# A hybrid conformer/Mamba-2 block on eight cores: 2 MB units in the mix stage of the weight ring, and four small changes around it

## The chip, the cores and the metric

The kernel runs on all 8 cores of one Trainium2 chip, and every core runs the same program on its own 32 positions. The time is the device time of one execution, in microseconds, of the slowest core. Engine names in the rows are PE (TensorE matmul), PEld (TensorE weight load), DVE (VectorE), ACT (ScalarE), POOL (GpSimd) and SP (SyncE, which issues nearly all DMAs here).

## What is computed

One layer over 256 positions of width 2048, in float32:

```python
h = rmsnorm(x, norm_mix_pre)
c_a, c_g, z, xbc, dt_raw = split(h @ w_in)
u = silu(layernorm(causal_depthwise_conv31(c_a * sigmoid(c_g))))       # 1024 channels
xs, bm, cm = split(silu(causal_conv4(xbc)))                            # 1024 + 512 + 512
y = ssd_chunked(xs, softplus(dt_raw + bias), -exp(a_log), bm, cm) + xs * d
y = group_rmsnorm(y * silu(z)) * ssd_norm_w                            # 4 groups
x = x + rmsnorm(concat[u, y] @ w_out, norm_mix_post)
h = rmsnorm(x, norm_ffn_pre)
x = x + rmsnorm((silu(h @ w_gate) * (h @ w_up)) @ w_down, norm_ffn_post)
```

The weights are 200 MB, and each core needs all of them for its 32 positions.

## The kernel before

**Split.** Each core owns 32 rows (OWN) and gets a window of all positions up to its last one, padded to 256 rows, because the SSD part needs the x and B columns of every earlier position. The whole weight stream passes through every core.

**The ring.** Weights come through one SBUF ring of 8 slots of 2 MB (`ring`, SLOTS, STEP = 4096 floats a partition). `stream` lists the units in the order of use. A unit is WIDE (4 MB, 32 KB a partition) or STEP (2 MB, 16 KB a partition). A WIDE unit takes two neighbouring slots that begin at an even one, and is brought by two transfers, one with the even partitions and one with the odd (`slice(q, P, 2)`), so that each is 64 rows of 32 KB. A STEP unit is one transfer of 128 rows of 16 KB. Where a WIDE unit would begin at an odd slot, that slot is passed over (`turn += turn % 2 if wide else 0`), and stays unused for the lap.

**Who sets the order.** SyncE (L304 to L318) issues the loads of x and of the dt weights, and then all 102 transfers of the ring in order. Ahead of transfer t it waits for two things: that transfer t-3 has landed (FLIGHT = 3, L311; the rows put this wait down to L314), and that the units that lay in its slots have been multiplied (L313, `must_be_free`). TensorE waits for all parts of a unit, multiplies it, and counts `multiplied` up with the last product of the unit.

**The mix stage.** MIX_ORDER is written out by hand. "block" units (2 MB) hold two blocks of 128 columns each for B and xs, multiplied over the whole window of 256 positions (L802, 32 products a unit). "glu" units (4 MB, four of them) and the one "c" unit (4 MB) are multiplied for 64 positions, "z" units (4 MB, two) for 32. The order is block 0, block 1, glu 0, glu 1, block 2, block 3, glu 2, glu 3, c, block 4, z 0, z 1, block 5. PE goes through each WIDE unit in two halves (MIX_STEPS) and counts it free after the second. With slots: these 20 transfers, a passed-over slot ahead of z 0 (it would begin at turn 15 and begins at 16) and another ahead of w_out.

**Around it.** x is squared on ACT (L373, 2048 elements a half window), its root taken (L376), inverted on DVE (L519), the rows scaled on DVE (L521), turned by PE into channels (L746), and weighted with the norm's gain into x_t. Then come the dt columns (L755), and block 0. After block 0, PE spreads the two post-norm weights over the partitions (L877, two products) into banks 4 and 5, ACT copies them to `post_g` (L420), and `segments` (L817 to L819) waits for that copy, since it writes the same banks. The layer norm over the conv channels takes its mean and its variance by eight products each with a 1/1024 matrix (L825, `ln_stat`), accumulated in PSUM.

**From w_out on.** w_out (4 units of 4 MB), the gate and up weights (24 units of 4 MB or 3 MB), w_down (10 units of 4 MB), three single chunks of 1 MB and two halves of 0.5 MB. Each row stage has a norm: ACT squares with a sum (L475), PE joins the sums of the four tiles (L929), ACT roots (L481), DVE inverts (L683). At the end DVE makes the output row in two halves (L722), and SP and ACT each store one half.

Of the kernel before, what the change touches and what calls it, by code (L numbers as in the profile page):

```python
# [56 lines left out]
SLOTS = 8  # L57
FLIGHT = 3
GLU_K = WIDE // (2 * DC)
GLU_UNITS = KC // GLU_K  # L60
C_K = WIDE // (GROUPS * P)
# [4 lines left out]
Z_K = WIDE // DS  # L66
# [5 lines left out]
MIX_ORDER = ([u for i in range(GLU_UNITS // 2) for u in (("block", 2 * i), ("block", 2 * i + 1), ("glu", 2 * i), ("glu", 2 * i + 1))]  # L72
# [3 lines left out]
MIX_STEPS = [step for kind, n in MIX_ORDER for step in ([(kind, n)] if kind == "block" else [(kind, 2 * n), (kind, 2 * n + 1)])]  # L76
# [20 lines left out]
def build(nc, x_win, x_own, params, post, w_dt, w_glu, w_c, w_blocks, w_z, w_out, w_ffn, w_down, w_last, w_end, out):  # L97
    ctx = ExitStack()
    with ctx:
# [23 lines left out]
        taps_prod, e = sb("taps_prod", [P, OWN, TAPS], rows_at)  # L123
        seg_rhs, e = sb("seg_rhs", [P, WH, HEADS, OWN], e)
# [4 lines left out]
        scores, e = sb("scores", [P, WH, GROUPS, OWN], e)  # L129
        z_silu, e = sb("z_silu", [P, GPT * GW], e)  # L130
# [27 lines left out]
        stat = keep("stat", [P, 32])  # L158
        sm = keep("sm", [P, 8, WH, HEADS])
        u_near = keep("u_near", [P, CB, NEAR])  # L160
# [6 lines left out]
        xs_t = keep("xs_t", [P, SB, WIN])  # L167
        row_at = place["at"]
# [3 lines left out]
        post_rows, e = sb("post_rows", [TILES, 2, RW], e)  # L172
        of_tile, e = sb("of_tile", [TILES, TILES, OWN], e)
# [8 lines left out]
        eps, warm = stat[:, 0:1], stat[:, 30:32]  # L182
        x_ssq, x_rms, x_rstd = stat[:, 2:4], stat[:, 4:6], stat[:, 6:8]
# [16 lines left out]
        eps_set, blank, consts, skip_made = sem("eps_set"), sem("blank"), sem("consts"), sem("skip_made")  # L200

        row_sq, row_rms, row_inv, rows_scaled = sem("row_sq"), sem("row_rms"), sem("row_inv"), sem("rows_scaled")
# [12 lines left out]
        u_biased, ln_mean, ln_cent, ln_sq = sem("u_biased"), sem("ln_mean"), sem("ln_cent"), sem("ln_sq")  # L215
        ln_var, ln_rms, ln_inverse, ln_step, u_ready = (sem("ln_var"), sem("ln_rms"), sem("ln_inverse"),
# [18 lines left out]
        def over(ap, n):  # L235
# [4 lines left out]
        stream = [({"glu": w_glu, "c": w_c, "block": w_blocks, "z": w_z}[kind][n], STEP if kind == "block" else WIDE)  # L240
                  for kind, n in MIX_ORDER]
# [60 lines left out]
        def _(sp):  # L302
# [14 lines left out]
            sp.wait_ge(stored, 16 * 2)  # L317


        CONSTS = 8 + TILES  # L320

        @block.gpsimd
        def _(pool):
# [39 lines left out]
        def _(act):  # L363
# [63 lines left out]
            for m in range(2, 8):  # L427
                conv_block_act(m)
# [660 lines left out]
```

## Time and profile before

| what | us |
|---|---|
| median of 3 executions | 607.22 |
| the three | 606.05, 607.22, 626.47 |
| the profiled execution | 606.05 |
| its span, slowest core (core 3) | 604.3 |
| spans of the 8 cores | 597.3 to 604.3 |
| PE busy, its share of the span | 366.3 (61%) |
| DVE / ACT busy | 63.7 / 54.3 |
| DMA packets | 200.49 MB, mean 332 GB/s |

Times in the rows are microseconds from the core's first instruction. "SPq L313" is SyncE's queue at line 313. A row of the chain gives start, duration, and what the chain ran through. A row of the timeline gives start, duration, engine, line, operation and count, and the idle time before it. fp32 products stand as two matmul instructions each, so x64 at L802 is one block unit. DMA share is the busy time of the 16 DMA engines over the stretch. The profiled execution lies 1.7 us above its span.

### The profile page before, as it was taken

Reading aid. Unit: us, or ns where it says so; the run is one execution under the profiler, and the core shown is the slowest. Engines: PE = TensorE matmul, PEld = TensorE weight load, DVE = VectorE, ACT = ScalarE, POOL = GpSimd, SP = SyncE. Lnnn points to the kernel's source line nnn. Section 1 sums busy time; section 2 is a strip of 40 time slices with the busy share of each in tenths; the row PEclk is TensorE's granted clock in tenths of the full one; section 3 lists DMA queues with packets and bytes.
Section 4 is the critical chain, followed back from the end, with each engine's and each line's share of the span. In section 5 each row is a group of like instructions: output and inputs, shape, how many; then the busy total and the mean of one; then the engine's idle time right before and its main releaser. Section 6 shows DMA issues by size and latency. Waiting matters only on the chain.

```text
span 604.3 us, 5668 instructions; the slowest of 8 cores (597.3 to 604.3 us)
## 1 busy us (share of the span) xinstructions
PE 366.3 (61%) x2541; PEld 184.0 (30%) x2541; DVE 63.7 (11%) x117; ACT 54.3 (9%) x107; POOL 5.5 (1%) x26
## 2 busy tenths in 40 slices
PE   2899999999955533554355334545545434544365
PEld 2775585587611101110111001111112212222132
DVE  1340211376300100000000000000000000000001
ACT  4150312121410200000000000000000100000000
POOL 3000000000000000000000000000000000000000
PEclk9999999999986767777776777677676687676767
DMA  8999998999999999999999999999999999999994
GB/s 263 344 347 324 343 346 300 313 301 351 342 337 338 349 335 338 343 344 347 334 341 335 343 347 335 346 340 328 356 339 342 335 341 346 336 346 346 347 322 158
DMA packets 9823, 200.49 MB, mean 332 GB/s; under 512 B 1732, under 2 KB 2244, under 8 KB 2632
## 3 DMA queue, kind: packets, MB, share of 16 engines
q1 hardware_dynamic: 9360, 199.50, 97.4%
q10 hardware_dynamic: 440, 0.64, 0.4%
q8 instruction: 20, 0.33, 0.2%
q14 instruction: 3, 0.02, 0.0%
HBM read 199.87 MB, written 0.26 MB: 331 GB/s over the span
## 4 chain that ended last, share of the span: by engine, by line
DMA 83%; PE 15%; ACT 1%; DVE 0%; issue 0%; SPq 0%; DVEq 0%
DMA ring<-in_w_ffn 45%; DMA ring<-in_w_down 21%; PE ps L802 9%; DMA ring<-in_w_out 6%; DMA ring<-in_w_blocks 4%; PE ps L778 3%; DMA ring<-in_w_z 3%; DMA ring<-in_w_last 2%; DMA x_rows<-in_x_win 2%; DMA ring<-in_w_end 1%; PE ps L746 0%; ACT xs_t L373 0%; PE ps L755 0%; PE ps L877 0%; DVE x_rows L521 0%
## 5 line engine op out<-in xcount | busy, mean ns | idle before, releaser
L982 PE MATMUL ps<-ring,h_t 128*32 128x512 f32 (+1 forms) x768 | 128.3, 835 | 133.9 <-DMA ring<-in_w_ffn 133.1
L920 PE MATMUL ps<-ring,hid_t 128*32 128x256 f32 x704 | 63.1, 532 | 67.9 <-DMA ring<-in_w_down 65.3
L982 PEld LDWEIGHTS ps<-ring,h_t 128*32 128x32 f32 x768 | 35.3, 155 | 224.9 <-issue 223.8
L802 PE MATMUL ps<-x_t,ring 128*128 128x256 f32 x384 | 84.6, 380 | 0.0
L802 PEld LDWEIGHTS ps<-x_t,ring 128*128 128x128 f32 x384 | 72.4, 190 | 11.5 <-issue 2.0
L920 PEld LDWEIGHTS ps<-ring,hid_t 128*32 128x32 f32 x704 | 31.5, 150 | 99.1 <-issue 90.5
L709 DVE TENSOR_TENSOR hidden<-ps,silu_gate 128x512 f32<-128x512 f32 (+1 forms) x3 | 1.9, 647 | 261.4 <-PE ps L982 261.4
L778 PE MATMUL ps<-ring,x_t 128*64 128x512 f32 x128 | 28.1, 595 | 0.0
L503 ACT ACTIVATE silu_gate<-ps 128x512 f32<-128x512 f32 (+1 forms) x3 | 1.7, 563 | 237.7 <-PE ps L982 237.7
L920 PE MATMUL ps<-ring,y_t 128*32 128x512 f32 x64 | 12.5, 954 | 13.3 <-DMA ring<-in_w_out 13.3
L600 DVE SCALAR_TENSOR_TENSOR xs_t<-x_pad,par,xs_t 128x256 f32<-128x256 f32 x24 | 11.6, 484 | 36.8 <-ACT x_pad L406 36.2
L746 PE MATMUL ps<-ident,x_rows 128*128 128x128 f32 x32 | 7.2, 418 | 12.7 <-DVE x_rows L521 12.7
L716 DVE TENSOR_TENSOR scaled<-ps,post_g 128x256 f32<-128x256 f32 x2 | 0.8, 425 | 131.3 <-ACT sq_work L475 131.3
L778 PEld LDWEIGHTS ps<-ring,x_t 128*64 128x64 f32 x128 | 8.9, 137 | 18.0 <-issue 18.0
L475 ACT ACTIVATE sq_work<-ps 128x256 f32<-128x256 f32 (+1 forms) x3 | 1.4, 456 | 143.9 <-PE ps L920 143.9
L746 PEld LDWEIGHTS ps<-ident,x_rows 128*128 128x128 f32 x32 | 6.6, 227 | 13.1 <-issue 11.3
L573 DVE TENSOR_TENSOR taps_prod<-u_near,par 128x992 f32<-128x992 f32 x8 | 9.5, 1190 | 3.5 <-ACT u_near L434 3.3
L920 PEld LDWEIGHTS ps<-ring,y_t 128*32 128x32 f32 x64 | 3.1, 164 | 21.7 <-issue 21.7
L577 DVE TENSOR_REDUCE u<-taps_prod 128x32 f32<-128x992 f32 x8 | 9.5, 1186 | 0.3
L404 ACT ACTIVATE xs_t<-ps,par 128x256 f32<-128x256 f32 x8 | 4.5, 568 | 35.7 <-PE ps L802 35.7
L857 PE MATMUL ps<-ring,x_t 128*32 128x256 f32 x128 | 7.5, 381 | 0.0
L920 PE MATMUL ps<-ring,u 128*32 128x512 f32 x64 | 7.5, 595 | 0.0
(149 smaller groups left out, 144.9 us busy)
## 6 DMA issues: line engine op xcount, KB each, us to landing
ring<-in_w_ffn SPq DMA_DIRECT2D x32, 2048.0 KB, 18.5
ring<-in_w_down SPq DMA_DIRECT2D x20, 2048.0 KB, 18.4
ring<-in_w_ffn SPq DMA_DIRECT2D x16, 1536.0 KB, 13.8
ring<-in_w_glu SPq DMA_DIRECT2D x8, 2048.0 KB, 18.5
ring<-in_w_out SPq DMA_DIRECT2D x8, 2048.0 KB, 18.2
ring<-in_w_blocks SPq DMA_DIRECT2D x6, 2048.0 KB, 18.8
ring<-in_w_z SPq DMA_DIRECT2D x4, 2048.0 KB, 16.2
ring<-in_w_c SPq DMA_DIRECT2D x2, 2048.0 KB, 19.0
```

The lines of the kernel that those rows point to most:

```text
L404: act.activation(dst, src, ACT.Identity, bias=pcol("xb", i), scale=pcol("xw", i * TAPS4 + TAPS4 - 1)).then_inc(x_first, 1)
L503: act.activation(silu_gate[:, i % 2, 0:width], ps[:, pass_banks(i)[0], 0:width], ACT.Silu).then_inc(gate_silu, 1)
L573: dve.tensor_tensor(taps_prod[:, :, :], windows(u_near[:, b, at:at + 1], [1, OWN], [1, TAPS]), pcol("dw_w", b * TAPS, TAPS).unsqueeze(1).t ...
L577: dve.tensor_reduce(u[:, b, :], taps_prod[:, :, :], AXIS_X, ALU.add).then_inc(conv_done, 1)
L600: dve.scalar_tensor_tensor(dst, x_pad[:, m % 2, k:k + WIN], pcol("xw", i * TAPS4 + k), dst, ALU.mult, ALU.add).then_inc(x_tap, 1)
L709: dve.tensor_tensor(hidden[:, i % 2, 0:width], ps[:, pass_banks(i)[1], 0:width], silu_gate[:, i % 2, 0:width], ALU.mult).then_inc(hid_made, 1)
L746: last = pe.transpose(ps[:, q, i * P:(i + 1) * P], x_rows[:, h, (k0 + i) * P:(k0 + i + 1) * P], ident[:, :])
L778: last = pe.matmul(near_tile(NB * g + b, j), x_t[:, k, WIN - NEAR:WIN], w[:, i, g, b, j, :], start=(k == 0), stop=(k == KC - 1))
L802: last = pe.matmul(ps[:, block_bank(m), 0:WIN], w[:, b, k, :], x_t[:, k, :], start=(k == 0), stop=(k == KC - 1))
L857: last = pe.matmul(tile(Z_BANK, j)[:, 0:GPT * GW], x_t[:, k, WIN - OWN:WIN], w[:, i, j * GPT * GW:(j + 1) * GPT * GW], start=(k == 0), sto ...
L920: last = pe.matmul(tile(bank, j)[:, 0:width], chunk, w[:, i, j, b, :], start=(first and i == 0), stop=(final and i == len(chunks) - 1))
L982: last = pe.matmul(tile(pass_banks(i)[g], j)[:, 0:width], h_t[:, k, :], w[:, g, j, :], start=(k == 0), stop=(k == KC - 1))
```

## The change

- The mix stage uses 2 MB units throughout (GLU_K, C_K and Z_K count by STEP, not WIDE): 8 glu, 2 c, 4 z and 6 block units, each one transfer of 128 rows of 16 KB. No slot is passed over in it, or ahead of w_out. From w_out on the units stay as they were.
- MIX_ORDER is now block 0, glu 0, glu 1, block 1, glu 2, glu 3, block 2, glu 4, glu 5, block 3, glu 6, glu 7, c 0, c 1, block 4, z 0 to z 3, block 5.
- x is squared on ACT in its first 1088 columns and on DVE in the other 960. The rows aren't scaled: DVE scales the identity by the row's inverse root (`turn_by`), and PE turns x with an ordinary product by it.
- The layer norm's mean and variance take one product each over all 256 columns, and DVE adds up the eight blocks (tensor_reduce). The epsilon's root is then taken from SBUF.
- The post weights are spread after the first half of w_out's first unit, through banks 2 and 3; `of_tile` is made on POOL after x has been turned; the post rows are loaded after the decay was made, and x_own after the two roots. `segments` no longer waits for the copy.
- `join_sums` waits for each part's sum just ahead of its product. The output row is made in one piece and stored by one DMA from SP.

```diff
-GLU_K = WIDE // (2 * DC)
+GLU_K = STEP // (2 * DC)
-C_K = WIDE // (GROUPS * P)
+C_K = STEP // (GROUPS * P)
-Z_K = WIDE // DS
+Z_K = STEP // DS
-MIX_ORDER = ([u for i in range(GLU_UNITS // 2) for u in (("block", 2 * i), ("block", 2 * i + 1), ("glu", 2 * i), ("glu", 2 * i + 1))]
+MIX_ORDER = ([u for i in range(GLU_UNITS // 2) for u in (("block", i), ("glu", 2 * i), ("glu", 2 * i + 1))]
...
             for h in range(WH):
                 act.wait_ge(x_loaded[h], 16)
-                act.activation(xs_t[:, :, :].rearrange("p b t -> p (b t)"), x_rows[:, h, :], ACT.Square,
+                act.activation(xs_t[:, :, :].rearrange("p b t -> p (b t)")[:, 0:SQ_ACT], x_rows[:, h, 0:SQ_ACT], ACT.Square,
                                accum_out=x_ssq[:, h:h + 1]).then_inc(row_sq, 1)
...
+                dve.wait_ge(x_loaded[h], 16)
+                dve.scalar_tensor_tensor(xs_t[:, :, :].rearrange("p b t -> p (b t)")[:, SQ_ACT:D], x_rows[:, h, SQ_ACT:D], 1.0 / D,
+                                         x_rows[:, h, SQ_ACT:D], ALU.mult, ALU.mult,
+                                         accum_out=x_part[:, 2 * h:2 * h + 1]).then_inc(row_part, 1)
...
-                dve.tensor_scalar(x_rows[:, h, :], x_rows[:, h, :], x_rstd[:, h:h + 1], None, ALU.mult).then_inc(rows_scaled, 1)
+                dve.tensor_scalar(turn_by[:, h, :], ident[:, :], x_rstd[:, h:h + 1], None, ALU.mult).then_inc(turn_made, 1)
...
-                    last = pe.transpose(ps[:, q, i * P:(i + 1) * P], x_rows[:, h, (k0 + i) * P:(k0 + i + 1) * P], ident[:, :])
+                    last = pe.matmul(ps[:, q, i * P:(i + 1) * P], x_rows[:, h, (k0 + i) * P:(k0 + i + 1) * P], turn_by[:, h, :],
+                                     start=True, stop=True)
...
-                for b in range(CB):
-                    last = pe.matmul(ps[:, LN_BANK, at:at + OWN], mean_w[:, :], src[:, b, :], start=(b == 0), stop=(b == CB - 1))
-                last.then_inc(done, 1)
+                pe.matmul(ps[:, LN_BANK, at:at + CB * OWN], mean_w[:, :], src[:, :, :].rearrange("p b t -> p (b t)"),
+                          start=True, stop=True).then_inc(done, 1)
...
-                if (kind, n) == ("block", 0):
-                    pe.wait_ge(post_loaded, 16)
-                    for i in range(2):
-                        last = pe.matmul(ps[:, POST_BANK + i, :], of_tile[:, :, :].rearrange("p j t -> p (j t)"),
-                                         post_rows[:, i, :], start=True, stop=True)
-                    last.then_inc(post_spread, 1)
...
-                pe.wait_ge(sums_squared, n + parts)
                 for i in range(parts):
+                    pe.wait_ge(sums_squared, n + i + 1)
...
-            for part in range(2):
-                at = slice(part * RW // 2, (part + 1) * RW // 2)
-                dve.scalar_tensor_tensor(h_row[:, at], scaled[:, at], inv, x_res[:, at], ALU.mult, ALU.add).then_inc(out_made, 1)
+            dve.scalar_tensor_tensor(h_row[:, :], scaled[:, :], inv, x_res[:, :], ALU.mult, ALU.add).then_inc(out_made, 1)
```

## Rows read from the trace of the kernel before

**Rows 1.** The page, part 2: GB/s in 40 slices of 15.1 us each.

```profile
GB/s 263 344 347 324 343 346 300 313 301 351 342 337 338 349 335 338 343 344 347 334 341 335 343 347 335 346 340 328 356 339 342 335 341 346 336 346 346 347 322 158
```

**Rows 2.** The chain that ended last, in order of time: start, duration, what.

```profile
37.08 1.91 PE ps L877 x4
...
69.81 27.82 PE ps L802 x128
97.63 7.04 PE ps L778 x32
...
105.30 15.72 DMA ring<-in_w_z
...
121.04 21.42 DMA ring<-in_w_blocks
```

**Rows 3.** The timeline of SyncE: each row a run of issued transfers.

```profile
87.64 0.33 SPq L314 DMA_DIRECT2D ring<-in_w_blocks  x1
104.74 10.49 SPq L314 DMA_DIRECT2D ring<-in_w_z  x4
...
133.98 39.21 SPq L314 DMA_DIRECT2D ring<-in_w_out  x8
```

**Rows 4.** Waits of SyncE's queue, 95 to 140 us: total, times, longest.

```profile
SPq L313 <- PE ps L778: 22.4, 2, 16.7
```

**Rows 5.** The view of the cores: span and mean granted clock.

```profile
core 2: 603.3 us, clock 0.800
core 3: 604.3 us, clock 0.793
core 4: 603.7 us, clock 0.801
core 5: 597.3 us, clock 0.799
```

**Rows 6.** Windows of cores 2, 3, 4, 5; last columns: clock, DMA share, GB/s.

```profile
100.00:112.00 12.00, 12.00 (x64) 4.40 (x62) 0.32 (x1) 1.89 (x3) 0.00 (x0) 1.00 0.98 352
112.00:150.00 38.00, 38.00 (x320) 29.13 (x317) 26.76 (x33) 7.84 (x16) 0.00 (x0) 1.00 0.99 321
185.00:585.00 400.00, 187.53 (x1403) 64.72 (x1395) 4.89 (x9) 8.07 (x15) 0.00 (x0) 0.72 1.00 341
...
100.00:112.00 12.00, 12.00 (x61) 4.17 (x59) 0.07 (x1) 2.14 (x3) 0.00 (x0) 1.00 0.91 303
112.00:150.00 38.00, 38.00 (x321) 29.05 (x318) 27.07 (x33) 8.02 (x17) 0.00 (x0) 1.00 0.99 317
185.00:585.00 400.00, 191.78 (x1395) 66.49 (x1395) 4.89 (x9) 8.09 (x15) 0.00 (x0) 0.71 1.00 341
...
100.00:112.00 12.00, 12.00 (x57) 4.14 (x58) 1.45 (x3) 2.54 (x4) 0.00 (x0) 1.00 0.67 236
...
100.00:112.00 12.00, 12.00 (x68) 4.57 (x66) 0.69 (x1) 1.24 (x2) 0.00 (x0) 1.00 1.01 380
```

**Rows 7.** The timeline at the start: the first half window's square and scaling.

```profile
7.35 1.91 ACT L373 ACTIVATE xs_t<-x_rows 128x2048 f32<-128x2048 f32 x1 [3.60 <-DMA x_rows<-in_x_win]
...
9.92 1.29 DVE L521 TENSOR_SCALAR x_rows<-x_rows,stat 128x2048 f32<-128x2048 f32 x1
```

**Rows 8.** The timeline at 144 us: the eight products of the layer norm's mean.

```profile
144.03 1.97 PE L825 MATMUL ps<-u,mean_w 128*128 128x32 f32 x16
```

**Rows 9.** The timeline of the last 5 us.

```profile
599.65 1.01 PE L929 MATMUL ps<-stat,same_token 128*128 128x1 f32 x4 [0.60 <-ACT sq_work L475]
...
601.27 0.88 DVE L722 SCALAR_TENSOR_TENSOR h_row<-scaled,stat,x_res 128x256 f32<-128x256 f32 x2
...
602.18 0.35 ACTq L512 DMA_DIRECT2D out_rows<-h_row  x1
```

**Rows 10.** The page, part 6: size and median us from issue to landing.

```profile
ring<-in_w_out SPq DMA_DIRECT2D x8, 2048.0 KB, 18.2
ring<-in_w_blocks SPq DMA_DIRECT2D x6, 2048.0 KB, 18.8
```

More of the change, by code:

```diff
@@ L237, in over @@
             return ap.unsqueeze(2).to_broadcast([P, ap.shape[1], n])
-        stream = [({"glu": w_glu, "c": w_c, "block": w_blocks, "z": w_z}[kind][n], STEP if kind == "block" else WIDE)
-                  for kind, n in MIX_ORDER]
+        stream = [({"glu": w_glu, "c": w_c, "block": w_blocks, "z": w_z}[kind][n], STEP) for kind, n in MIX_ORDER]
         AT_OUT = len(stream)
@@ L510, in _ @@
             row_root(2)
-            act.wait_ge(out_made, 2)
-            act.dma_start(out[:, RW // 2:RW], h_row[:, RW // 2:RW]).then_inc(stored, 16)
         @block.vector
@@ L770, in glu_unit @@
             def glu_unit(n):
-                w = unit(AT["glu", n // 2], n % 2).rearrange("p (k g b j c) -> p k g b j c", k=GLU_K // 2, g=2, b=NB, j=NT)
-                for i in range(GLU_K // 2):
-                    k = GLU_K // 2 * n + i
+                w = unit(AT["glu", n]).rearrange("p (k g b j c) -> p k g b j c", k=GLU_K, g=2, b=NB, j=NT)
+                for i in range(GLU_K):
+                    k = GLU_K * n + i
                     for g in range(2):
@@ L779, in glu_unit @@
                                                  start=(k == 0), stop=(k == KC - 1))
-                if n % 2:
-                    last.then_inc(multiplied, 1)
+                last.then_inc(multiplied, 1)
             def c_unit(n):
-                w = unit(AT["c", n // 2], n % 2).rearrange("p (k j c) -> p k j c", k=C_K // 2, j=NT)
-                for i in range(C_K // 2):
-                    k = C_K // 2 * n + i
+                w = unit(AT["c", n]).rearrange("p (k j c) -> p k j c", k=C_K, j=NT)
+                for i in range(C_K):
+                    k = C_K * n + i
                     for j in range(NT):
@@ L851, in z_unit @@
             def z_unit(n):
-                w = unit(AT["z", n // 2], n % 2).rearrange("p (k c) -> p k c", k=Z_K // 2)
-                for i in range(Z_K // 2):
-                    k = Z_K // 2 * n + i
+                w = unit(AT["z", n]).rearrange("p (k c) -> p k c", k=Z_K)
+                for i in range(Z_K):
+                    k = Z_K * n + i
                     for j in range(TILES):
@@ L938, in _ @@
                     xs_turn(XS_UNITS - 1)
+                    pe.wait_ge(post_loaded, 16)
+                    pe.wait_ge(of_tile_made, 2)
+                    for i in range(2):
+                        last = pe.matmul(ps[:, POST_BANK + i, :], of_tile[:, :, :].rearrange("p j t -> p (j t)"),
+                                         post_rows[:, i, :], start=True, stop=True)
+                    last.then_inc(post_spread, 1)
                 if n == 2:
```

81 lines of the change are left out of this document (50 added, 31 removed).

## The prediction

> **What bounds the kernel now.** I read first the page's slices: the core moves about 340 GB/s almost from end to end [rows 1]. The exceptions are the first slice (263), slices 7 to 9 (300, 313, 301), from 91 to 136 us, and the last (158). The time is thus the bytes over the DMA rate, plus stretches where the rate is lower, plus a start and a tail. The windows give the steady rate: 341 GB/s from 185 to 585 us at a DMA share of 1.00 [rows 6]. A 2 MB transfer (2.097 million bytes) is then worth 2.097/0.341 = 6.15 us. No saving on PE, ACT or DVE there can count, except in the tail.
>
> Then the chain of waits. In its first part it runs through PE, and it turns to DMA at 105.30 us [rows 2]. That says which wait was lost: SyncE could not issue a transfer because PE hadn't freed a slot. SyncE's queue waited there for the glu products 22.4 us in 2 waits, the longest 16.7 [rows 4]. The timeline of SyncE puts it: block 4 is issued at 87.64, which is the landing of transfer 11 (counted from 0 in the ring); by the rule of three in flight, the next, z's first half, could go when transfer 12 landed, 87.64 + 6.15 = 93.8; it went at 104.74, 10.9 us late [rows 3]. For a while two transfers are in flight, then one, then none.
>
> Its cause is the layout of the ring. z 0 would begin at an odd slot, passes it over and takes turns 16 and 17; so it needs turns 8 and 9, which is the whole glu 2, free at 97.63 + 7.04 = 104.67 [rows 2], and the chain shows just this.
>
> What it costs is in the windows. From 100 to 112 us core 3 moves 303 GB/s, so it loses 12 × 38/341 = 1.3 us; core 4 moves 236, 3.7 us; but core 5 moves 380 then, and core 2 352 [rows 6]. From 112 to 150 us core 3 moves 317 and core 2 321: 38 × 24/341 = 2.7 us and 2.2 us, at a DMA share of 0.99. The engines look full there, so this second loss may or may not belong to the lag.
>
> **The change part by part.**
>
> *2 MB units and the new order.* PE's work up to the end of glu is the same products: 8 blocks of columns at 27.82/2 = 13.9 us a unit, and 7.04 us per 4 MB of glu, 3.5 us per 2 MB [rows 2]. Before, glu ends at 97.63 + 2 × 7.04 = 111.7. Now 1.91 us of post weights [rows 2] are out of it, and the start is about 1.8 us earlier (below), so it ends near 108.0. Counting back: block 3 ends at 108.0 − 7.0 = 101.0, glu 5 at 87.1, glu 4 at 83.5. Transfer t needs the unit of transfer t−8. The late ones against their due time (landing of t−3, at 6.15 us each from 93.8 for transfer 12): z 0 (15) needs glu 4, 83.5 against 93.8; z 1 (16) glu 5, 87.1 against 99.9; z 2 (17) needs block 3, 101.0 against 106.1; block 5 (19) needs glu 7, 108.0 against 118.4. The first half of w_out's second unit (22) needs block 4 and z 0. Block 4 ended at 133.98 before, as the issue of w_out shows [rows 3], now 3.7 earlier at 130.3, and z 0 some 2 us on: 132.3 against 136.9. The least margin is about 5 us, and no wait of SyncE for PE is left. Alternating 13.9 us blocks with 7 us of glu doesn't bring an early stall either: transfer 11 (glu 6) needs block 1, done about 41 us (two blocks, four glu units; 13.9 + 7 + 13.9 + 7) ahead of block 3: 101.0 − 41.8 = 59.2 against a landing of 69.2.
>
> What this returns is bounded from both sides. Least: only the loss from 100 to 112 us, and the slowest core after that is core 2, at 603.3 now [rows 5], which loses nothing there (352 against 341). So the slowest core goes from 604.3 to 603.3 or, where core 2 no longer gets what core 3 leaves, 603.7: a gain of 0.6 to 1.0. Most: the loss to 150 us as well. Core 3 then gains 4.0 and core 2 −0.4 + 2.2 = 1.8, so core 2 would be slowest, at 601.5: a gain of 2.8. I take the middle, 1.8, because in 112 to 150 us the same lag is still at work (block 4's slot kept w_out back to 133.98, against transfer 17 at about 128), yet the share of 0.99 says that the engines had packets.
>
> The Trainium skill bears on this place ("HBM Reference", Specifications (TRN2)): two cores of a domain share its bandwidth, and one that streams alone gets more than its share. The trace agrees so far: as core 4 fell to 236, core 5 rose to 380 [rows 6]. By that rule a stall is a loss of the pair, not of the core; what it would make of the time is rival C.
>
> *16 KB rows in place of 32 KB for 14 transfers.* Blocks have these rows already: 18.8 us to landing against 18.2 for w_out's 32 KB rows, with three in flight [rows 10]. Over three that is up to 0.2 us a transfer, 14 × 0.2 = 2.8 us as the upper end; but blocks were in flight among the glu and z transfers, whose stretch was slow anyway. At a whole rate of 340 in slices with many blocks (344, 347) [rows 1] I see no loss: the lower end is 0, and I take 0.
>
> *Square split, x scaled in its turning.* ACT's square goes from 1.91 us over 2048 columns to about 1.91 × 1088/2048 = 1.0, with DVE beside it on 960; scaling 128 × 128 in place of 128 × 2048 takes 1.29 us down to 0.2 or so [rows 7]. With a small DVE addition that is 0.7 + 1.1 = 1.8 us earlier for PE. An ordinary fp32 product is two instructions where the turning was one, so up to 2 us of it could be given back. On the end either is worth 0, since the DMA stream covers it; if the cover were gone it would be worth those 1.8 us. The loads of x_own and of the post rows only change places in the same bytes.
>
> *One layer-norm product each.* It takes 1.97 us to perhaps 0.5, twice [rows 8], and puts two DVE reductions of some 0.4 us into u's chain. Both lie under the transfers; 0.
>
> *Post weights in the output stage.* PE's 1.91 us [rows 2] move between w_out's first and second half, and ACT's copy comes ahead of y's squares. PE then waits for w_out's second half of units, which land at 6.15 us each, so it is hidden, with some 5 us to spare; 0 on the end.
>
> *Tail.* The four instructions of the joined sum take 1.01 us from the second part's sum on [rows 9]. Two of them can now run while ACT squares that part: −0.5. The output row in one piece takes 0.7 to 0.88 us in place of 0.88, so its only store is issued 0.0 to 0.15 us before the second of the old ones (602.18) [rows 9]. It carries 128 KB more than that one did, which at 341 GB/s is up to 0.4. The tail is −0.5 with an error of 0.3.
>
> **The sum.** −1.8 − 0.5 = −2.3 us on the profiled execution of 606.05: 603.75. The two undisturbed times shown, 606.05 and 607.22, have a mean of 606.6, and the median is the upper of them. I put the forecast at 606.6 − 2.3 = **604.3 us**, 2.9 below the median or 0.4% of the mean. A measurement of this kernel can tell about 2% from no change, 12 us, and that is far more than all that the DMA engines stood idle.
>
> **The rivals.**
>
> A: the lag goes, but little comes back (chance 0.22). For it: what core 4 loses, core 5 moves, and the engines' share was 0.99 where the second loss lies. Against it: core 3's share of 0.91. Then the gain is 0.6 and the tail's 0.5: 606.6 − 1.1 = 605.5.
>
> B: the slower side: 16 KB rows cost more than 32 KB rows (0.13). Place: the 14 transfers of glu, c and z, 29 MB, from about 10 to 137 us. Price: up to 0.2 us each by the landing times, and if the returned bandwidth is also bound by it, nothing of the 1.8 comes. 606.6 + 2.8 − 0.5 = 608.9. It decides from 2.3/14 = 0.16 us a transfer, a rate of 332 in place of 341.
>
> C: everything comes back, and cores 2 and 3 even out, as two that draw on one rate (0.15). For it: when core 3 falls to 303, core 2 rises to 352. Against it: their spans lie only 1.0 us apart, though their losses don't. Together they move 655 and then 638 GB/s of their steady 682 [rows 6], a loss of 12 × 27/682 + 38 × 44/682 = 2.9 us; their mean span of 603.8 [rows 5] becomes 600.9, which is 3.4 under 604.3. With 0.8 from the tail that is 602.4. (The rule in "HBM Reference" of the Trainium skill, above, is this one.)
>
> D: the change doesn't do what it says (0.03): a new order, with a stall of its own, say block 3 late by more than the 5 us of margin. 10 us late cost about 1.3 us on core 3, so this is again 606 to 608.
>
> The forecast keeps 0.47.
>
> **How the numbers follow.** The range is from C's 602.4 less 1.4 for the spread of executions, to near B's 608.9: 601.0 to 608.0, which leaves out about half of B and a little of C. All cases lie within 12 us of the time before. Faster by over 2%: 0.02 (a bandwidth effect that I don't see). Slower by over 2%: 0.02. Within 2%: 0.96.
>
> **What would show it.** Right: SyncE's queue has no wait for PE over 1 us between 90 and 140 us; the chain is on DMA from the first landings, or turns to it well ahead of 100 us; cores' windows from 100 to 112 us all show 335 to 345 GB/s; PE starts block 0 about 1.8 us earlier, or when it has landed; L929's second product begins alone after the last sum; landing times of glu and z near 18.4. The 112 to 150 us window decides between the forecast (about 330), A (320) and C (341). Wrong: a wait of SyncE for PE at block 2 or 3, or 19 us landings in the whole mix stage.

## The result, and the profile after

The median of six executions is 602.28 us after the change (601.36 to 612.36) and 606.57 us before it (605.15 to 626.47). The ratio is 0.9943 [0.992, 0.9966]: 3.5 us faster, between 2.1 and 4.9. Forecast were 604.3 us and a gain of 2.3, a ratio of 0.9962. Rival C's gain of 4.2 is a ratio of 0.9931; it takes 0.8 us from the tail where the forecast takes 0.5, and with 0.5 it would be 3.9 and 0.9936. The interval holds all of them, so the time alone doesn't choose; the profile has to. The profiled execution of after is the longest of the six, 612.36 us, and cores 0 and 1 had a lower clock in it than in the others; so I read its cores 2 to 7.

The cores of after: span and mean granted clock.

```profile
core 0: 608.3 us, clock 0.721
core 1: 610.6 us, clock 0.719
core 2: 599.9 us, clock 0.755
core 3: 597.6 us, clock 0.748
core 4: 599.6 us, clock 0.794
core 5: 601.0 us, clock 0.789
core 6: 598.9 us, clock 0.800
core 7: 599.3 us, clock 0.802
```

Before, core 3 was slowest at 604.3 and the fastest took 597.3 [rows 5]: a spread of 7.0 us, and cores 2 to 7 alone had the same. Cores 2 to 7 now lie within 3.4 us, and their slowest is 3.3 us under the old one. The mean fell less, from 601.4 (all eight; 601.5 over cores 2 to 7) to 599.4. The same holds over more executions: on the chip of experiment 9, on the mean of 14 executions of before and 6 of the change, the mean core went from 597.7 to 595.5 and the slowest from 600.9 to 597.2. So of some 3.7 us there the cores' mean gives 2.2, and the rest is that they end closer together.

The timeline of SyncE, core 4, after: each row is a run of issued transfers.

```profile
85.10 0.33 SPq L319 DMA_DIRECT2D ring<-in_w_c  x1
90.92 0.33 SPq L319 DMA_DIRECT2D ring<-in_w_blocks  x1
97.11 19.41 SPq L319 DMA_DIRECT2D ring<-in_w_z  x4
122.40 0.33 SPq L319 DMA_DIRECT2D ring<-in_w_blocks  x1
128.96 31.58 SPq L319 DMA_DIRECT2D ring<-in_w_out  x6
```

Block 4 goes at 90.92 and z's first transfer at 97.11, one landing (6.2 us) behind it, where before 17.1 us lay between them [rows 3]. Four z transfers in 19.41 us are again one per landing, and w_out follows block 5 by 6.6. The waits of SyncE's queue, core 4, 90 to 140 us (total, times, longest), name what it waits for:

```profile
SPq L319 <- DMA ring<-in_w_z: 23.3, 4, 6.1
SPq L319 <- DMA ring<-in_w_c: 12.0, 2, 6.2
SPq L319 <- DMA ring<-in_w_blocks: 5.6, 1, 5.6
SPq L319 <- DMA ring<-in_w_glu: 5.4, 1, 5.4
```

All are landings; the 22.4 us on the glu products [rows 4] are gone. In the chain of core 4 from 0 to 180 us every piece from 2.88 us on is a transfer, where before the chain ran through PE up to 105.30 [rows 2]:

```profile
85.10 18.61 DMA ring<-in_w_c
...
103.73 18.66 DMA ring<-in_w_z
...
122.40 18.98 DMA ring<-in_w_blocks
```

What that returned is in the windows of cores 4, 5, 2 and 3, in this order (last columns: clock, DMA share, GB/s):

```profile
100.00:112.00 12.00, 12.00 (x69) 6.03 (x69) 2.15 (x4) 3.13 (x5) 0.00 (x0) 1.00 1.01 347
112.00:150.00 38.00, 38.00 (x306) 29.18 (x303) 26.81 (x33) 7.94 (x17) 0.00 (x0) 1.00 1.01 342
185.00:585.00 400.00, 194.07 (x1412) 66.81 (x1416) 4.90 (x9) 8.07 (x15) 0.00 (x0) 0.71 1.00 341
...
100.00:112.00 12.00, 12.00 (x62) 6.34 (x62) 1.66 (x4) 3.22 (x6) 0.00 (x0) 1.00 0.99 340
112.00:150.00 38.00, 38.00 (x312) 28.88 (x308) 27.31 (x34) 7.85 (x16) 0.00 (x0) 1.00 1.01 341
...
112.00:150.00 38.00, 38.00 (x309) 29.08 (x306) 26.81 (x33) 7.84 (x16) 0.00 (x0) 1.00 1.00 341
...
112.00:150.00 38.00, 38.00 (x305) 29.15 (x302) 26.82 (x33) 7.86 (x17) 0.00 (x0) 1.00 1.01 342
```

The steady rate is the same 341. From 100 to 112 us, where cores 3 and 4 had 303 and 236 before [rows 6], cores 2 to 7 have 340 to 347. And from 112 to 150, the window that was to decide, cores 2 and 3 go from 321 and 317 to 341 and 342: all of it came back, as C had it, where the forecast's half would have shown some 330.

For the most part this second loss isn't a short queue. On core 3 of before the four z transfers had gone by 115.2 us, and w_out's first was due at 128.4, when z's third landed; in between three were in flight, and still the window shows, at a DMA share of 0.98:

```profile
116.00:128.00 12.00, 12.00 (x74) 9.66 (x71) 8.81 (x10) 3.89 (x8) 0.00 (x0) 1.00 0.98 300
```

All eight cores of before have 300 to 333 there, cores 2 to 7 of after 329 to 340. At 104.74, when z's first transfer went, block 4 was still in flight (it landed at 105.9), so this core came down to one transfer, not to none as the prediction has it.

Landing times of single transfers cut the span into four parts. They are counted from 0 in the ring, which has 101 transfers, not the 102 of the text on the kernel before; the means are of all cores before, and of cores 2 to 7 after:

| part | before | after | difference |
|---|---|---|---|
| start to landing 12 | 95.2 | 96.4 | +1.2 |
| landing 12 to 22 | 64.6 | 62.3 | −2.3 |
| landing 22 to the last | 435.65 | 435.2 | −0.45 |
| last landing to the end | 5.97 | 5.52 | −0.45 |

With cores 2 to 7 on both sides the differences are +1.5, −2.6, −0.5 and −0.4. The first row is later by something that no step of the prediction has. The tail is the term of −0.5. Its timeline on core 4:

```profile
594.75 0.38 PE L940 MATMUL ps<-stat,same_token 128*128 128x1 f32 x2
...
595.41 0.38 PE L940 MATMUL ps<-stat,same_token 128*128 128x1 f32 x2 [0.28 <-ACT sq_work L484]
...
596.40 0.75 DVE L743 SCALAR_TENSOR_TENSOR h_row<-scaled,stat,x_res 128x512 f32<-128x512 f32 x1
...
597.17 0.35 SPq L321 DMA_DIRECT2D out_rows<-h_row  x1
```

The first part's product runs at 594.75, while ACT squares the second; only 0.38 us of product is left behind the last sum, where it was 1.01 [rows 9]. But the one large store takes longer: core 4 ends 599.6 − 597.17 = 2.4 us behind its issue, where core 3 of before ended 604.3 − 602.18 = 2.1 behind the later of two [rows 5, 9]. Over the fourteen profiles of this document, each on the mean of its cores, last sum to last store issued is 1.8 to 1.9 us with the new tail and 2.3 to 2.4 with the old, and store to end 2.4 to 2.5 against 2.1 to 2.2. The edit is thus worth about 0.2 us net; what is left of the 0.45 lies ahead of the last sum, where the profiles differ among themselves by 0.2.

PE's timeline, core 4, after: the turning, block 0, block 3 with the glu products behind it, and the layer norm's product.

```profile
10.48 9.36 PE L767 MATMUL ps<-turn_by,x_rows 128*128 128x128 f32 x64 [10.48 <-DVE turn_by L536]
...
22.53 7.17 PE L822 MATMUL ps<-x_t,ring 128*128 128x256 f32 x32
...
88.64 14.08 PE L822 MATMUL ps<-x_t,ring 128*128 128x256 f32 x64
102.65 7.09 PE L800 MATMUL ps<-ring,x_t 128*64 128x512 f32 x32
...
142.25 0.70 PE L843 MATMUL ps<-u,mean_w 128*128 128x256 f32 x2
```

Block 3 ends at 102.65, and z's third transfer, which needs its slot, was due and went at 109.7: a margin of 7 us, and 4.0 to 7.0 over cores 2 to 7. But on the mean PE doesn't start block 0 earlier. It does so on this core, at 22.53 where before had

```profile
25.44 7.30 PE L802 MATMUL ps<-x_t,ring 128*128 128x256 f32 x32
```

and by 0.65 us on core 6; on the other six it starts 0.1 to 2.5 us later (22.6 to 23.9 on cores 1, 3 and 5, against 21.4 to 22.6). The mean of the eight is 22.9 against 22.4.

### The profile page after: what moved, and what is told of

It reads as the page before. It is cut to its first block, busy times and chain, and to the rows that moved or that the text cites. A ratio compares the mean times of both kernels' runs of the same rounds, so it can differ in the third digit from the quotient of the medians.

```text
span 610.6 us, 5680 instructions; the slowest of 8 cores (597.6 to 610.6 us)
## 1 busy us (share of the span) xinstructions
PE 398.6 (65%) x2545; PEld 197.7 (32%) x2545; DVE 65.4 (11%) x124; ACT 53.2 (9%) x107; POOL 6.1 (1%) x26
## 4 chain that ended last, share of the span: by engine, by line
DMA 69%; PE 29%; DVE 1%; ACT 1%; issue 0%; DVEq 0%; SPq 0%; ACTq 0%
DMA ring<-in_w_ffn 44%; DMA ring<-in_w_down 21%; PE ps L822 16%; PE ps L800 6%; DMA ring<-in_w_last 2%; PE ps L875 1%; PE ps L767 1%; PE ps L810 1%; DMA x_rows<-in_x_win 1%; DMA ring<-in_w_end 1%; PE ps L931 1%; PE ps L866 0%; PE ps L953 0%; PE ps L854 0%; PE ps L777 0%
## 5 line engine op out<-in xcount | busy, mean ns | idle before, releaser
L999 PE MATMUL ps<-ring,h_t 128*32 128x512 f32 (+1 forms) x768 | 138.1, 890 | 123.7 <-DMA ring<-in_w_ffn 122.9
L931 PE MATMUL ps<-ring,hid_t 128*32 128x256 f32 x704 | 61.5, 521 | 67.0 <-DMA ring<-in_w_down 65.5
L822 PE MATMUL ps<-x_t,ring 128*128 128x256 f32 x384 | 99.6, 428 | 0.0
L822 PEld LDWEIGHTS ps<-x_t,ring 128*128 128x128 f32 x384 | 82.9, 217 | 17.0 <-issue 3.0
L800 PE MATMUL ps<-ring,x_t 128*64 128x512 f32 x128 | 34.0, 693 | 0.0
L800 PEld LDWEIGHTS ps<-ring,x_t 128*64 128x64 f32 x128 | 9.9, 154 | 21.4 <-issue 21.4
L767 PE MATMUL ps<-turn_by,x_rows 128*128 128x128 f32 x64 | 9.5, 323 | 11.1 <-DVE turn_by L536 11.1
L767 PEld LDWEIGHTS ps<-turn_by,x_rows 128*128 128x128 f32 x64 | 9.4, 238 | 11.0 <-issue 11.0
L931 PE MATMUL ps<-ring,u 128*32 128x512 f32 x64 | 10.0, 766 | 0.0
L931 PE MATMUL ps<-ring,y_t 128*32 128x512 f32 x64 | 8.6, 700 | 0.5 <-DVE y_t L698 0.5
L810 PE MATMUL ps<-ring,x_t 128*64 128x256 f32 x64 | 8.8, 438 | 0.0
## 6 DMA issues: line engine op xcount, KB each, us to landing
ring<-in_w_ffn SPq DMA_DIRECT2D x32, 2048.0 KB, 18.4
ring<-in_w_ffn SPq DMA_DIRECT2D x16, 1536.0 KB, 13.9
ring<-in_w_blocks SPq DMA_DIRECT2D x6, 2048.0 KB, 18.4
```

The costliest lines, as they stand in the source:

```text
L767: last = pe.matmul(ps[:, q, i * P:(i + 1) * P], x_rows[:, h, (k0 + i) * P:(k0 + i + 1) * P], turn_by[:, h, :], start=True, stop=True)
L800: last = pe.matmul(near_tile(NB * g + b, j), x_t[:, k, WIN - NEAR:WIN], w[:, i, g, b, j, :], start=(k == 0), stop=(k == KC - 1))
L810: last = pe.matmul(near_tile(C_BANK, j)[:, 0:CW], x_t[:, k, WIN - NEAR:WIN], w[:, i, j, :], start=(k == 0), stop=(k == KC - 1))
L822: last = pe.matmul(ps[:, block_bank(m), 0:WIN], w[:, b, k, :], x_t[:, k, :], start=(k == 0), stop=(k == KC - 1))
L931: last = pe.matmul(tile(bank, j)[:, 0:width], chunk, w[:, i, j, b, :], start=(first and i == 0), stop=(final and i == len(chunks) - 1))
L999: last = pe.matmul(tile(pass_banks(i)[g], j)[:, 0:width], h_t[:, k, :], w[:, g, j, :], start=(k == 0), stop=(k == KC - 1))
```

## The experiments

Each ran against the kernel before on the same chip. The chips differ: before took 602.67 us on that of the first four kernels, 608.45 on that of the second four, 602.16 on that of the last four. So only ratios are compared across them. The change whole ran on the first chip of all and on the last, not on the other two, and of before there is a profile from its first chip alone. "Late" means behind the landing that the transfer waits for by the rule of three in flight.

**1. The units and the order alone.** The kernel before with GLU_K, C_K and Z_K by STEP, the new MIX_ORDER, and nothing else.

```diff
-GLU_K = WIDE // (2 * DC)
+GLU_K = STEP // (2 * DC)
-C_K = WIDE // (GROUPS * P)
+C_K = STEP // (GROUPS * P)
-Z_K = WIDE // DS
+Z_K = STEP // DS
...
```

> The kernel before with the 2 MB units and the new order of the mix stage alone; turning, layer norm, post weights and tail as before. Theory (the gain is the issue lag of SyncE at 94 to 134 us): ratio to the kernel before 0.995 (-3 us), no wait of SyncE for PE over 1 us in 90 to 140 us, 112 to 150 us at 340 to 345 GB/s on every core at full clock, the tail from the last landing to the end about 6.0 us as before. Rival (part of the gain comes from the other edits, through contention or the tail): ratio 0.998 to 0.999, with windows of 112 to 150 us still near 330.

Measured: 0.9963 [0.9945, 0.998]. No core has a late issue, and core 1's window is:

```profile
112.00:150.00 38.00, 38.00 (x323) 28.98 (x320) 27.08 (x33) 8.16 (x17) 0.00 (x0) 1.00 1.01 348
```

The other cores show 343 to 350. So the units and the order remove the lag by themselves, and the rate up to 150 us comes back with it. The old tail takes 5.69 us here, not the 6.0 expected.

**2. All the rest, without them.** The kernel after with the units, the order and the MIX_STEPS of before.

```diff
-GLU_K = STEP // (2 * DC)
+GLU_K = WIDE // (2 * DC)
-C_K = STEP // (GROUPS * P)
+C_K = WIDE // (GROUPS * P)
-Z_K = STEP // DS
+Z_K = WIDE // DS
...
```

> The kernel after with the units and order of before (4 MB in the mix stage, slots passed over), all the other edits kept. Theory: ratio 0.999 (-0.5 us, the tail alone), SyncE late by about 10 us at z's first transfer, 112 to 150 us at 317 to 330 GB/s, tail 5.5 us. Rival (the rest carries part of the gain): ratio 0.997 or less.

Measured: 0.9960 [0.9945, 0.9975]: as much as the other half, where the tail alone would give 0.999. SyncE's timeline, core 4:

```profile
89.18 0.33 SPq L321 DMA_DIRECT2D ring<-in_w_blocks  x1
102.87 12.26 SPq L321 DMA_DIRECT2D ring<-in_w_z  x4
```

The lag is still there, 102.87 − 89.18 − 6.15 = 7.5 us here and 7.1 to 9.2 over the cores, 8.2 on the mean. The kernel of experiment 3, which lags like before (7.1 to 11.3, mean 9.4), has 9.4 on this chip. So it is shorter by 1.3 us of the 1.91 of post weights that PE no longer does ahead of it. The windows of cores 6 and 7 show what it still costs:

```profile
100.00:112.00 12.00, 12.00 (x74) 5.03 (x70) 0.69 (x1) 0.60 (x1) 0.00 (x0) 1.00 1.00 371
...
100.00:112.00 12.00, 12.00 (x62) 4.27 (x60) 0.00 (x0) 2.23 (x3) 0.00 (x0) 1.00 0.91 311
112.00:150.00 38.00, 38.00 (x314) 28.81 (x311) 27.50 (x34) 7.90 (x17) 0.00 (x0) 1.00 0.99 334
```

Core 7, the lower one, moves 311 in place of the 236 of before's core 4 [rows 6], and its neighbour 371; the two have 341 on the mean. All eight have 345.9 there on the mean, so nothing is lost in this window; from 112 to 150 us they have 331.5, where experiment 1's have 346.4 on the same chip: 38 × 14.9/345 = 1.6 us. "HBM Reference" in the Trainium skill (Specifications (TRN2)) says that the two cores of a domain share its bandwidth and that one streaming alone gets more than its share; 371 beside 311 agrees with that.

Of the 2.4 us that this kernel gains, the traces show about one: against the kernel of experiment 3 on this chip (316.9 and 334.1 GB/s in the two windows, on the mean) it has 12 × 29/345 − 38 × 2.6/345 = 0.7 us, and the tail gives 0.2. What makes the rest isn't shown.

**3. The length of the rows.** The kernel before, but the two transfers of a glu, c or z unit take all 128 rows and half the columns each: 16 KB rows in place of 32 KB, with nothing else moved. This is rival B's doubt by itself.

```diff
...
-                sp.dma_start(ring[rows, at:at + size], src[rows, :]).then_inc(part_loaded[slot], 16)
+                sp.dma_start(ring[rows, at + cols.start:at + cols.stop], src[rows, cols]).then_inc(part_loaded[slot], 16)
```

> The kernel before with its 4 MB units of the mix stage brought in two halves of columns, 128 rows of 16 KB each, in place of even and odd rows of 32 KB; slots, order and waits unchanged. Tests whether 16 KB rows cost anything (after landed transfer 12 at 96.4 us on average against 95.2 before). Theory of a row cost: transfer 12 lands about 1.2 us later than before, ratio 1.002, and the same in the whole stage. Rival (rows don't matter, the early loss of after is something else): transfer 12 within 0.4 us of 95.2, ratio 1.000 with the same lag at z.

Measured: 1.0013 [0.999, 1.0037]. B's +2.8 us would be 1.0046, outside the interval, which leaves room for 2.2; and landing 12 comes at 94.8 us, as in experiment 2 with its 32 KB rows. The lag stays at 8.4 to 10.6 us. The row length is no cost that can be seen.

**4. The passed-over slot put back.** The kernel after, with z 0 pushed to the next even slot, so that a slot is passed over ahead of w_out too.

```diff
-            turn += turn % 2 if wide else 0
+            turn += turn % 2 if wide or n == AT["z", 0] else 0
```

> The kernel after, but a slot is passed over ahead of z 0 and another ahead of w_out, as before; units stay 2 MB. SyncE must then wait for block 4 ahead of w_out's first transfer: 132 us against a due time near 127, a lag of 5 to 7 us with two transfers still in flight, and no lag at z. Theory A (two in flight fill the engines, only an empty queue costs): ratio to after 1.000, so 0.994 to 0.995 of before, 112 to 150 us at 340 or more. Theory B (a short queue costs too, which would explain the slow 112 to 150 us of before): 1 to 1.5 us slower than after, 112 to 150 us near 330.

Measured: 0.9953 [0.9934, 0.9972], which can't be told from the change whole. The lag moved: z is late by 1.6 us at most, w_out's first transfer by 4.2 to 6.1. SyncE's timeline of core 0 shows it, 132.21 − 121.10 = 11.1 us in place of 6.2:

```profile
121.10 0.33 SPq L319 DMA_DIRECT2D ring<-in_w_blocks  x1
132.21 7.27 SPq L319 DMA_DIRECT2D ring<-in_w_out  x3
```

Its rate from 112 to 150 us is 336 to 345 over the cores, 341.5 on the mean, where experiment 1's have 346.4. So this lag of 4 to 6 us costs about 38 × 4.9/345 = 0.5 us: two transfers are still in flight, and they nearly fill the engines.

**5. More work on PE ahead of the stage.** The kernel after, with the products of `segments` done seven times. 18 more pairs of products, each pair 0.86 us apart on core 7's timeline, are 15.5 us.

```diff
-                for s in range(SEG_BANKS):
+                for s in [s for _ in range(7) for s in range(SEG_BANKS)]:
```

> The kernel after, with the six products of the segments made seven times over in place of once: the same results, and six times 2.8 us = 17 us more on PE ahead of block 1. Theory (an issue lag is the loss, and after has 6 to 7 us of margin at its third z transfer): the lag comes back at 10 us or more, so the whole gain of after goes and more, ratio to before 0.998 to 1.005, windows of 100 to 150 us at 310 to 330. Rival (PE's time in the mix stage doesn't matter, the gain is in the form of the transfers or in the tail): ratio still 0.994 to 0.995.

Measured: 1.0054 [1.0036, 1.0073], 611.65 us; two other kernels with 2 MB units took 599.3 and 599.5 on this chip. So it is 12 us slower by 15.5 of extra work: the margin is no longer there, and the lag is 8.9 to 14.4 us at z's third transfer. The windows of core 7, the slowest:

```profile
100.00:112.00 12.00, 12.00 (x51) 6.01 (x50) 1.45 (x3) 1.26 (x3) 0.00 (x0) 0.91 0.72 252
112.00:150.00 38.00, 38.00 (x202) 26.45 (x202) 12.47 (x17) 8.69 (x16) 0.00 (x0) 0.94 0.94 304
```

252 and 304 GB/s, at a DMA share of 0.72 and 0.94; against the 341 and 345 of experiment 7's mean core these two stretches hold 3.1 + 4.5 us of the loss. This is the causal test of the diagnosis: give PE lateness, more than before had, and more than the gain is gone, though the units have 2 MB.

**6. The post weights alone.** The kernel before with the post rows' load, the two products, the copy and `of_tile` moved as in the change, so that `segments` doesn't wait for the copy either. Its core:

```diff
-                if (kind, n) == ("block", 0):
-                    pe.wait_ge(post_loaded, 16)
...
+                    pe.wait_ge(post_loaded, 16)
+                    pe.wait_ge(of_tile_made, 2)
```

> The kernel before with the post weights spread in the output stage alone; 4 MB units, turning, layer norm and tail as before. The run with all the other edits gained 0.4% where I expected 0.1%, with a lag at z of 7 to 9 us in place of 8.4 to 10.6. Theory (the 1.9 us that leave PE shorten the lag, and the lag is what costs): SyncE goes 1.9 us earlier at z 0, ratio 0.998 (-1.0 to -1.5 us), tail unchanged near 5.95 us. Rival (the gain of the rest is in the tail and the start): ratio 1.000.

Measured: 0.9948 [0.993, 0.9966], 608.45 to 605.72 us. One edit that I had priced at 0, and at 1.0 to 1.5 us by then, gives 3 us by itself. That it does so by a shorter lag is argued from experiment 2, since before has no profile on this chip. And this chip adds something of its own. The windows of cores 0 and 6 (the third-last column is the granted clock):

```profile
30.00:100.00 70.00, 70.00 (x318) 48.73 (x318) 17.19 (x45) 16.86 (x33) 0.00 (x0) 1.00 1.00 339
100.00:112.00 12.00, 12.00 (x75) 5.15 (x72) 0.69 (x1) 0.60 (x1) 0.00 (x0) 1.00 1.02 347
...
30.00:100.00 70.00, 70.00 (x291) 50.63 (x291) 15.93 (x43) 15.12 (x30) 0.00 (x0) 0.92 0.99 339
100.00:112.00 12.00, 12.00 (x57) 4.35 (x57) 1.46 (x3) 2.54 (x4) 0.00 (x0) 0.98 0.54 193
```

Core 0 runs at 1.00, is 6.5 us late, and loses nothing in this window (347); it ends at 597.0. Core 6 runs at 0.92 up to 100 us, is 13.9 us late, moves 193, and ends at 604.1; its neighbour is 13.7 late and moves 191. On these two, block 4 had landed 1.2 and 1.3 us ahead of z's first issue, so nothing was in flight. The price of a lag isn't linear.

**7. The order of before, with 2 MB units.** The kernel after, with two blocks and then four glu units in turn.

```diff
-MIX_ORDER = ([u for i in range(GLU_UNITS // 2) for u in (("block", i), ("glu", 2 * i), ("glu", 2 * i + 1))]
+MIX_ORDER = ([u for i in range(GLU_UNITS // 4) for u in ([("block", 2 * i), ("block", 2 * i + 1)] + [("glu", 4 * i + g) for g in range(4)])]
```

> The kernel after with 2 MB units but the order of before (block 0, block 1, glu 0 to 3, block 2, block 3, glu 4 to 7). After, the run with the units alone and the run with passed-over slots all landed transfer 12 near 95.7 to 96.4 us; the kernels with the order of before near 95 (94.8 with rows of 16 KB). If the order is the cause of this early loss: transfer 12 lands at 95.0 or earlier, ratio 0.001 to 0.002 under after's. If the one-transfer units are: 95.7 or later, and the ratio 0.994 to 0.996. The lag at z 0 is 1 to 2 us here, since it needs block 3.

Measured: 0.9856 [0.9835, 0.9876], 599.31 us. On cores 6 and 7, again at a clock of 0.92, z's first transfer is 7.3 to 7.7 us late, on the others 0 to 3.5. Core 6 keeps its rate all the same:

```profile
30.00:100.00 70.00, 70.00 (x295) 50.66 (x294) 15.94 (x43) 15.13 (x30) 0.00 (x0) 0.92 1.00 342
100.00:112.00 12.00, 12.00 (x51) 4.24 (x52) 1.46 (x3) 2.54 (x4) 0.00 (x0) 0.88 0.97 339
112.00:150.00 38.00, 38.00 (x288) 25.86 (x288) 24.37 (x27) 7.64 (x15) 0.00 (x0) 0.93 1.01 345
```

So the gain on this chip doesn't need the new order: this kernel lacks it, and the next one, which has it, takes the same time. How much of the 1.4% is the units' can't be told, as the other edits are in both, and the post weights alone gave 0.5% here.

**8. Four in flight.** The kernel after with a deeper queue.

```diff
-FLIGHT = 3
+FLIGHT = 4
```

> The kernel after with four ring transfers in flight in place of three. Theory (three in flight fill the 16 engines, share 1.00): ratio to before as after's, 0.994 to 0.996. Rival (each landing leaves a short dip with three in flight, steady rate 341): steady rate 343 or more, ratio 0.990 or less.

Measured: 0.9848 [0.9827, 0.9869], 599.46 us, the same as experiment 7. The ratio and a steady rate of 344 to 345 GB/s are those that I had given for the rival, but experiment 7, with three in flight, has 343 to 345 and the same time, so they are this chip's and not the fourth transfer's. On cores 4 to 7 PE didn't free slots in time for a fourth: core 7 issued z's third transfer 7.8 us and w_out's third 12.1 us behind the rule of four, and still moved 351 GB/s from 112 to 150 us.

**9. The change itself, once more**, as the control of the last three on their chip.

> The kernel after itself, as the control of this group. What it gains depends on how slow PE is in the mix stage of this chip: in the run with the post weights alone, cores 6 and 7 had a granted clock of 0.92 from 30 to 100 us and the deepest lag, and the kernel before took 608.45 us there. Theory: if before takes 602 to 604 here, the ratio is 0.994 to 0.996; if it takes 607 or more, 0.985 to 0.990; after stays at 598 to 602 either way.

Measured: 0.9934 [0.991, 0.9958], 602.16 to 598.64 us, which agrees with 0.9943. Its cores take 593.1 to 596.6 us, with 342 to 347 GB/s from 112 to 150. The page's landing times (2 MB each, median us) lie between the 18.4 that the prediction gave as the sign of being right and the 19 of being wrong:

```profile
ring<-in_w_glu SPq DMA_DIRECT2D x8, 2048.0 KB, 18.9
...
ring<-in_w_z SPq DMA_DIRECT2D x4, 2048.0 KB, 18.7
```

**10. The old way to turn x.** The kernel after, with the rows scaled again and turned by transposes.

```diff
-                dve.tensor_scalar(turn_by[:, h, :], ident[:, :], x_rstd[:, h:h + 1], None, ALU.mult).then_inc(turn_made, 1)
+                dve.tensor_scalar(x_rows[:, h, :], x_rows[:, h, :], x_rstd[:, h:h + 1], None, ALU.mult).then_inc(turn_made, 1)
...
-                    last = pe.matmul(ps[:, q, i * P:(i + 1) * P], x_rows[:, h, (k0 + i) * P:(k0 + i + 1) * P], turn_by[:, h, :],
-                                     start=True, stop=True)
+                    last = pe.transpose(ps[:, q, i * P:(i + 1) * P], x_rows[:, h, (k0 + i) * P:(k0 + i + 1) * P], ident[:, :])
```

> The kernel after with the rows scaled and turned by the transposing product as before; the square stays split. In after the ordinary products took 9.36 us for both halves where the turning took 7.2 with a pause between, and PE began block 0 at 22.5 us, as before. Theory: PE begins block 0 1.0 to 1.8 us earlier where the unit has landed (it lands at 19 to 20.5 us), all of PE's mix work is so much earlier, and the time is as the control's (ratio within 0.001), since no core waits for a slot. Rival (PE's start still matters): ratio 0.002 under the control's.

Measured: 0.9934 [0.9911, 0.9958], the control's ratio. PE's timeline, core 3:

```profile
11.67 6.15 PE L765 MATMUL ps<-ident,x_rows 128*128 128x128 f32 x32 [11.67 <-DVE x_rows L534]
...
20.52 7.17 PE L819 MATMUL ps<-x_t,ring 128*128 128x256 f32 x32
```

The turning takes 32 instructions and 6.15 us, where the product by the scaled identity takes 64 and 9.36 (core 4 of after; 8.8 to 9.8 over its cores); block 0 starts at 20.52 to 21.35 on cores 1, 3 and 5, and over all eight 2.7 us ahead of the control on the mean. The time doesn't move, so both are covered.

**11. Both together:** the old turning and four in flight.

> The same with four transfers in flight: the largest margin of all, meant as the best version. Theory: with the queue never short there is nothing to return, so ratio within 0.001 of the control's, and 112 to 150 us at 341 to 347. Rival (even a short queue of one or two now and then costs): 0.002 or more under the control's.

Measured: 0.9940 [0.9917, 0.9963]. No gain on the control. Here nothing is late even by the rule of four, to within 0.3 us, so this is the run that says what a fourth transfer in flight is worth: nothing that can be seen.

**12. The post weights put back.** The kernel after, with experiment 6 undone: 1.91 us on PE again after block 0, and `segments` waits for the copy.

```diff
-                    pe.wait_ge(of_tile_made, 2)
...
+                if (kind, n) == ("block", 0):
+                    pe.wait_ge(post_loaded, 16)
```

> The kernel after with the post weights spread after block 0 as before (1.9 us more on PE ahead of glu). Theory (with 2 MB units the margin at the third z transfer is 6 to 7 us, so 1.9 us are covered): ratio as the control's within 0.001, and no lag at full clock; on a core with clock 0.92 a lag of some us may show. Rival (PE's 1.9 us cost in themselves): ratio 0.002 or more above the control's.

Measured: 0.9950 [0.993, 0.997], no lag, 341 to 348 GB/s from 112 to 150 us. The ratio is 0.0016 above the control's, between the 0.001 of the theory and the 0.002 of the rival, and the intervals overlap. The post weights lie inside the margin: block 3 ends 0.8 to 3.7 us ahead of the due time of z's third transfer, where the control has 4.0 to 5.7. So no slot is waited for, and whether their move gives up to 1 us or nothing can't be told, though on the chip of experiment 6 it gave 0.5% alone.

## Why the prediction was right or wrong

**What bounds the kernel.** Right: the loss is SyncE's late issue behind PE. It goes with the units and the order (experiment 1) and comes back with PE's work (5), and both are shown. What stays open is how a late issue lowers the rate from 112 to 150 us, the larger part of it. Three transfers are in flight there for most of the time, and yet all four kernels with 4 MB units have means of 316 to 325 GB/s from 116 to 128 us, where the change has 340 (experiment 9). The late kernels with 2 MB units don't settle it: experiment 5 is slow there with fewer in flight, while cores 6 and 7 of experiment 7 are 7 us late and lose nothing. The 4 MB z units, whose two transfers go together, may have a share in it; 4 MB units without a lag weren't run.

**No wait for PE is left.** Right on cores 2 to 7: the waits are all landings, and block 3 has 4.0 to 7.0 us in hand against 5 forecast. On core 4 it ended at 102.65 where 101.0 was worked out, and the due time was later too, 109.7 in place of 106.1.

**What it returns: this term was mis-sized.** The prediction took 1.8 us, the middle between 0.8 and 2.8, since the DMA share of 0.99 from 112 to 150 us said that the engines had packets. The mean core gained 2.3 us between landings 12 and 22, and the slowest one more, since the cores also drew together (3.4 us of spread among cores 2 to 7, 7.0 before). With a tail of 0.2, the 3.5 us measured leave 3.3 for this term. The rate on cores 2 and 3 from 112 to 150 us went whole, to 341 and 342. The step that failed is taking the middle because the share of 0.99 said that the engines had packets: that loss went with the lag. This is rival C's picture, whose 3.4 us for this term is the measured one; its 4.2 in all is too much by its tail of 0.8. That the time lies in the forecast's range owes something to luck: the return is short by 1.5 us, and the tail too large by 0.3.

**16 KB rows at 0.** For the row length right: experiment 3 shuts out B's 2.8 us. But landing 12 comes later with 2 MB units: at 95.2 to 96.4 us, mean 95.7, in the ten profiles that have them, and at 94.8 to 95.2, mean 94.9, in the four that have 4 MB units. That is 0.8 us on the mean. It isn't a price per transfer, as B had it: it is there at landing 3 (39.0 to 39.5 us against 38.4 to 38.8) and grows little from there. Nor is all of it bandwidth: from 0 to 95 us the four move 325 to 328 GB/s on the mean of their cores and the ten 323 to 326, a difference of 1.7 GB/s or 0.5 us. Experiment 3 says that it isn't the row length, experiment 7 (95.4) that it isn't the order alone. The cause stays open; a unit of its own in memory, with another distance from row to row, wasn't tried.

**PE 1.8 us earlier.** Wrong, and of no consequence. The prediction allowed for "up to 2 us" of it to be given back by the products in two instructions; they took 8.8 to 9.8 us in place of 5.6 to 7.3, and with what else changed at the start block 0 began 0.5 us later on the mean of the cores, 2.9 earlier on core 4 and up to 2.5 later on others. Experiment 10 shows that it is covered.

**Post weights at 0.** Wrong as a price, right only beside the other edit. "Hidden" was argued for the place that they move to; the place that they leave was PE's path to z's first transfer, and there less work shortens the lag (8.2 us on the mean in experiment 2, 9.4 in experiment 3). With the lag gone by other means it is worth nothing that can be told (12). The two halves of the change thus treat one loss: 0.9963 and 0.9960 alone, 0.9934 and 0.9943 together. The sum of the halves, 0.9923, lies inside both intervals, so that they don't add up is read from the traces (no lag is left to shorten), not from the ratios.

**Layer norm and tail.** The product took 0.70 us where "perhaps 0.5" was said, and is hidden. The tail fell by 0.45 us on the mean between these two profiles, against 0.5. That is luck: the edit itself gives 0.2. The prediction named a cost that it then didn't add, up to 0.4 us for the larger store; it measured 0.3.

**The chances.** "A bandwidth effect that I don't see" had 0.02 for faster by over 2%. The second chip showed a way to come near it that no case had: with PE at a granted clock of 0.92 on some cores the lag was 13.9 us even without the post weights (experiment 6), and kernels with 2 MB units took 599.3 and 599.5 us where before took 608.45, 1.4 to 1.5% less. That before's own lag was longer still there is an inference, and the change itself wasn't run on that chip.

## What to carry to other kernels

Write for each transfer when its slot comes free and when it is due, with passed-over slots counted, and look at the difference. At three in flight and 6.15 us a landing, a lag under 6 us leaves two in flight, one of 6 to 12 leaves one, and a longer one none. Here 4 to 6 us at w_out alone cost about 0.5 us (experiment 4), 7 to 9 us at z and 4 to 6 at w_out cost 1.6 (experiment 2), and nearly 14 emptied the queue (experiment 6). It isn't a price list: two cores of experiment 7 were 7 us late at no cost that can be seen. An edit that takes time off the engine that frees slots is worth something even where it "is hidden", as long as the lag is there, and nothing once it is gone; so price such edits together, not one by one. The margin is also what protects from a lower clock: with cores at 0.92 the kernels with 2 MB units still took 599.3 and 599.5 us. So the same edits may gain 0.6% on one chip and more on another; the 1.4 to 1.5% here are of near relatives of the change, not of the change itself.

## What the runs showed of the hardware

- With two 2 MB transfers in flight for part of it, a stretch of 38 us nearly kept its rate (336 to 345 GB/s in experiment 4 against 343 to 350 in experiment 1), and four don't raise it over three (experiments 11 and 10: steady rates of 343 to 345 and 342 to 345).
- The DMA share can read 0.99 at 317 to 321 GB/s while the same stretch gives 341 and 342 without the lag: the share doesn't say that nothing is lost. It read 0.98 at 300 GB/s with three transfers in flight.
- Of eight cores of one chip that run the same program some had a granted clock of 0.92 in the mix stage and others 1.00, and with 4 MB units the slow ones issued late and ended late (604.1 against 597.0 us, experiment 6). With 2 MB units cores 6 and 7, at the same 0.92, ended with the others (594.1 and 596.1 among 594.1 to 597.6, experiment 7).
- 32 tiles of 128 × 128 in fp32 took 64 instructions and 8.8 to 9.8 us to turn by ordinary products, and 32 instructions and 5.2 to 6.5 us by transposes (the cores of after, and of experiment 10).
